# Second half's rows moved behind the modulation pieces in the opening, with four further pieces ahead of its turning

**Profile.** The page is one execution under the profiler, slowest core; times in us unless marked ns, Lnnn a source line. Parts: engine busy times, 40 slices in busy tenths (PEclk is TensorE's granted clock), DMA queues, the critical chain, the costliest instruction groups (busy, mean ns, idle before and its releaser), DMA issues. The chain is left out here.

```text
span 3969.1 us, 41921 instructions
## 1 busy us (share of the span) xinstructions
PE 3755.4 (95%) x16120; PEld 1717.6 (43%) x16120; DVE 2663.4 (67%) x3492; ACT 919.8 (23%) x1769; POOL 640.2 (16%) x497
## 2 busy tenths in 40 slices
PE   8999978999998999996999999899988999999998
PEld 4444433333333444442333333444576444444443
DVE  6978877888884787886888887355443343344676
ACT  3154322111112134422111111333342100000000
POOL 2000312111110000042111111000120022222541
PEclk9999998999999999998999999999999999999999
DMA  8110358999996401066899997311011111111454
GB/s 325 66 43 0 123 218 329 352 347 351 353 338 224 175 0 43 1 239 262 345 350 355 348 347 249 96 37 32 11 41 65 43 43 43 43 47 49 175 206 165
DMA packets 170965, 682.51 MB, mean 172 GB/s; under 512 B 16784, under 2 KB 62480, under 8 KB 121360
## 3 DMA queue, kind: packets, MB, share of 16 engines
q1 hardware_dynamic: 161264, 646.27, 43.1%
q0 software_dynamic: 9504, 33.56, 3.4%
HBM read 637.83 MB, written 41.94 MB: 171 GB/s over the span
## 5 line engine op out<-in xcount | busy, mean ns | idle before, releaser
L2165 PE MATMUL ps<-w_raw,h_act 128*64 128x512 f32 x2048 | 450.9, 592 | 1.3 <-ACT h_act L2283 1.3
L2220 PE MATMUL ps<-w_down,h_act 128*128 128x512 f32 x960 | 417.2, 592 | 0.6 <-DVE h_act L2407 0.6
L2165 PE MATMUL ps<-w_t,h_act 128*64 128x512 f32 x1536 | 342.0, 594 | 0.0
L3901 PE MATMUL ps<-h_act,arena_two 128*128 128x512 f32 x704 | 313.2, 592 | 1.8 <-ACT h_act L514 1.0
L1103 DVE SCALAR_TENSOR_TENSOR y<-y,par_one 128x1024 f32<-128x1024 f32 x240 | 307.5, 1281 | 3.3
L2220 PEld LDWEIGHTS ps<-w_down,h_act 128*128 128x128 f32 x960 | 180.1, 190 | 217.6 <-issue 215.2
L2165 PEld LDWEIGHTS ps<-w_raw,h_act 128*64 128x64 f32 x2048 | 147.5, 137 | 291.4 <-issue 289.8
L704 PE MATMUL ps<-h_act,arena_a 128*128 128x512 f32 x512 | 228.0, 605 | 11.5 <-ACT h_act L940 7.3
L3901 PE MATMUL ps<-arena_two 128*128 128x512 f32 x528 | 237.3, 592 | 0.0
L2743 PE MATMUL ps<-h_act,arena_two 128*128 128x512 f32 x544 | 235.1, 592 | 1.2 <-DVE h_act L525 1.0
L2139 POOL DMA_INDIRECT x_rows<-h_act,idx x30 | 136.8, 4560 | 575.9 <-DVE h_act L2453 575.9
(11 more groups left out here) (534 smaller groups left out, 5921.9 us busy)
## 6 DMA issues: line engine op xcount, KB each, us to landing
w_raw<-in_w_gate SPq DMA_DIRECT2D x128, 1024.0 KB, 7.5
w_raw<-in_w_up SPq DMA_DIRECT2D x128, 1024.0 KB, 9.9
w_down<-in_w_down SPq DMA_DIRECT2D x128, 1024.0 KB, 8.1
arena_two<-in_ffn_w_down SPq DMA_DIRECT2D x44, 1024.0 KB, 4.8
arena_two<-in_ffn_w_up SPq DMA_DIRECT2D x22, 1024.0 KB, 5.0
arena_b<-in_w_ada SPq DMA_DIRECT2D x32, 512.0 KB, 5.7
arena_two<-in_w_in SPq DMA_DIRECT2D x21, 512.0 KB, 3.7
arena_two<-x_rows SPq DMA_DIRECT2D x20, 512.0 KB, 7.1
```

Of the source, the lines that this page charges most:

```text
L2165: last = nc.tensor.matmul(out[w * TOK:(w + 1) * TOK, :], left[:, k, :], right[:, w, k, :], start=begins and k == 0, stop=k == KH1 - 1, ski ...
L2220: last = nc.tensor.matmul(ps[:, 4 + i, :], hidT[:, k * P:(k + 1) * P], down[:, c, k % 2, i * HALF:(i + 1) * HALF], start=(k == 0), stop=(k ...
L3901: last = nc.tensor.matmul(ps[:, q % 8, :], left[:, k, :], right[k], start=k == 0, stop=k == KH - 1)
```

**Timings so far.**

| what | value |
|---|---|
| time, median of 3 | 3972.92 us (3968.2 to 3978.95) |
| profiled execution, its own time | 3971.21 us |
| its span | 3969.1 us |
| granted TensorE clock, mean | 0.977 |
| TensorE busy | 3755.4 us (95%) |
| VectorE busy | 2663.4 us (67%) |
| ScalarE busy | 919.8 us (23%) |
| GpSimd busy | 640.2 us (16%) |
| first turning of the second half starts | 57.91 us |
| products of the second half start | 62.56 us |
| latent products start | 90.10 us |

**Task.**

```python
c_act = jax.nn.silu(c)
for l in range(DEPTH):
    mod = jnp.einsum('bd,dk->bk', c_act, w_ada[l]) + b_ada[l]
    shift1, scale1, gate1, shift2, scale2, gate2 = [m[:, None, :] for m in jnp.split(mod, N_MOD, axis=-1)]
    h = rms_norm(x, norm1_g[l]) * (1.0 + scale1) + shift1
    proj = jnp.einsum('bsd,dk->bsk', h, w_in[l])
    ...
    x = x + gate1 * mix
    h2 = rms_norm(x, norm2_g[l]) * (1.0 + scale2) + shift2
    x = x + gate2 * expert_choice_ffn(h2, w_router[l], w_gate[l], w_up[l], w_down[l])
```

**Modification.** The loads of the second half's row tiles move from between the pieces to behind the sixteenth; their squares move behind the last copy of the first half, their scalings behind the last piece. The 32 following pieces come in the order of vectors 3, 2, 5, 4 in the first block. The first four of them are loaded right behind the second half's rows and added on VectorE ahead of the copies of the turned second half; nine more are added where nine were added before.

```diff
-SECOND_ROWS_BEFORE = {8: 4, 10: 5, 12: 6, 14: 7}
-SECOND_ROWS_BEHIND = {10: 4, 12: 5, 14: 6, 15: 7}
 FIRST_WEIGHTS_BEFORE = {2: 0, 4: 1}
-EARLY_PIECES = 9
+EARLY_PIECES = (4, 9)
@@ Opening.sync
         for n in range(mod.n_pieces):
-            if n in SECOND_ROWS_BEFORE:
-                rows([SECOND_ROWS_BEFORE[n]])
             if n in FIRST_WEIGHTS_BEFORE:
                 weights(FIRST_WEIGHTS_BEFORE[n])
             mod.load(sp, n)
+        rows(range(4, QT))
         sp.dma_start(core.two[:], a["par_two"]).then_inc(self.two_loaded, 16)
@@ Opening.vector
         for n in range(mod.n_pieces):
             mod.add(dve, n)
-            if n in SECOND_ROWS_BEHIND:
-                scale(SECOND_ROWS_BEHIND[n])
+        for t in range(4, QT):
+            scale(t)
@@ mix_one, sync
                     opening.sync(sp, ...)
+                    sp.wait_ge(turned, KD)
+                    for n in range(EARLY_PIECES[0]):
+                        mod.load(sp, n)
                     load_later(sp, core, ar, a, l, entry, 2)
...
                 mod.load_bias(sp)
                 sp.wait_ge(turned, 2 * KD)
-                for n in range(mod.n_pieces):
+                for n in range(0 if opening is None else EARLY_PIECES[0], mod.n_pieces):
                     mod.load(sp, n)
@@ mix_one, scalar
                         keep_turned(0, k, OPENING_BANKS[k])
-                        if k >= 4:
-                            square_and_root(k)
+                    for t in range(4, QT):
+                        square_and_root(t)
                     for k in range(0, KD, 2):
                         act.wait_ge(turned, KD + k + 1)
                         keep_turned(1, k, OPENING_BANKS[4 + k % 4])
@@ mix_one, vector
+                def early(when):
+                    for _ in range(EARLY_PIECES[when]):
+                        mod.add(dve, pieces[0])
+                        pieces[0] += 1
...
                 nc.vector.memset(y[:, 1:, PAD + S:], 0.0).then_inc(edged, 1)
                 if opening is not None:
+                    early(0)
                     for k in range(1, KD, 2):
                         dve.wait_ge(turned, KD + k + 1)
                         nc.vector.tensor_scalar(h[:, k, HALF:], ...).then_inc(kept_dve, 1)
...
                 if opening is not None:
-                    for _ in range(EARLY_PIECES):
-                        mod.add(dve, pieces[0])
-                        pieces[0] += 1
+                    early(1)
                 gate(0)
@@ block_one
-        second = [(l, 3), (l, 4)] if l == 0 else [(DEPTH, 2), (DEPTH, 5)]
-        mod = Modulation(core, a, [(l, 2), (l, 5)] + second, ...)
+        rows = [(l, 3), (l, 2), (l, 5), (l, 4)] if l == 0 else [(l, 2), (l, 5), (DEPTH, 2), (DEPTH, 5)]
+        mod = Modulation(core, a, rows, ...)
```

More of the change, by code:

```diff
@@ L4267, in block_one @@
             opening = Opening(core, a, first, held, ar.y[:, 0, :], ar.y[:, KC, PAD:PAD + S], together.take(*Opening.NAMES))
-        second = [(l, 3), (l, 4)] if l == 0 else [(DEPTH, 2), (DEPTH, 5)]
-        mod = Modulation(core, a, [(l, 2), (l, 5)] + second, [ar.x[:, i, :] for i in range(4)], [ar.x[:, 4 + i, :] for i in range(4)],
+        rows = [(l, 3), (l, 2), (l, 5), (l, 4)] if l == 0 else [(l, 2), (l, 5), (DEPTH, 2), (DEPTH, 5)]
+        mod = Modulation(core, a, rows, [ar.x[:, i, :] for i in range(4)], [ar.x[:, 4 + i, :] for i in range(4)],
                          together.take(*Modulation.names(4)))
```

**Predicted.** The prediction took TensorE to bound the start of the first block, gapless from 29.84 us save 0.64 us. Its sum was 3972.9 plus 3.7 (later products) plus 1 (clock), given as 3977.5 us, range 3969 to 3984.

**Outcome.** The edit hardly moved the run time (+0.14%).

The changed kernel takes 3975.31 us (median of 19 runs, 3970.88 to 3982.92), the kernel before 3970.92 us in as many runs (3964.65 to 3978.95). The ratio is 1.0014 with a 95% interval of 1.0008 to 1.0020: 3.2 to 7.9 us slower, 5.6 us in the middle. (The two medians lie 4.4 us apart; the ratio is taken from all runs, not from the medians.) The profiled execution of the changed kernel has a span of 3972.9 us, 3.8 us over that of before.

What follows compares the result with a forecast made beforehand.

Steps and rivals of the forecast that it cites:

- a small loss: Whole kernel: 3977.5 us forecast against 3972.9 us before.
- within 0.3%: Whole kernel: a time within 0.3% of the kernel before, chance 0.93; faster 0.02, slower 0.05.
- 3.7 us for the later products: Second half's products: start at 66.2 us (57.7 plus 0.2, 4.9 and 3.4) against 62.56, 3.7 us later.
- Pieces ahead of the copies: Second half's turning: VectorE's four pieces, about 1.2 us each, precede the bank-emptying copies, so TensorE's last three turnings wait.
- No late turning: Second half: last gain near 50 us, last scaling ends at 57 to 58, turning starts about where it did, 57.9.
- The chain of four squares: ScalarE behind the last gain: four squares, each about 1.4 us with its root; last scaling some 7 us behind the gain.
- VectorE's four pieces of saved work fall into its idle time: After the second half's products: VectorE's saved work wins nothing, as latents, later convolutions and attention run at TensorE's pace.
- The two idle gaps and the clock: Around the short turnings: two TensorE idle gaps may lower the clock; one third chance of some 3 us adds 1.
- The rival by which the clock stays at half through the products behind the turning: First 27 us of products at half clock and early loads delaying later ones: 3985.5 us; chance of slower by over 0.3%, 0.05.
- Nothing later gives it back: Latents, later convolutions and attention run at TensorE's pace, so the 3.7 us delay stays to the end.

**Why the prediction was right.**

**The forecast of a small loss came out.** It was 3977.5 us, 4.6 over the 3972.92 us known then, and "within 0.3%" (its terms, 3.7 us for the later products and 1 us for the clock, add up to 3977.6). Measured were 3975.31 us, and 5.6 us more than before (ratio 1.0014, interval 1.0008 to 1.0020). The main cause is that TensorE starts the second half's products 4.73 us later (67.29 against 62.56 us), in two parts. The turning of the second half starts 1.46 us later, because the rows' squares now wait behind the last gain; and from its start to the first product it takes 3.27 us longer (7.92 against 4.65 us), because VectorE adds four pieces ahead of the copies that empty the PSUM banks which TensorE turns into.

**Pieces ahead of the copies: right, and the larger part.** The forecast said that four pieces ahead of VectorE's copies of the turned blocks would hold up the banks and so TensorE. The trace has the copies at 63.90 us instead of 58.99 and a new wait of 1.32 us inside the turning. With the pieces behind the copies and all else as changed, the products started at 64.07 us, 3.2 earlier. With the pieces as the only part of the change, they started at 64.45 us, 1.9 later than before. Part of the delay is hidden when the scaling ends early, since VectorE then starts the pieces over 1 us before TensorE turns (56.54 against 57.72 us).

**No late turning: wrong by 1.5 us, and made up by another term.** The forecast put the last gain near 50 us, the last scaling at 57 to 58 us, and so the turning where it was. The gain came at 52.0 us, the scaling ended at 59.3 and the turning started at 59.37. The mis-sized term is GpSimd, which makes the gains. The forecast took only its waits for VectorE away, some 3 us; they did go (3.06 us before, none after), but its 31 operations up to the last gain took 21.9 us together instead of 20.4. That is not the steps of the position angles (0.85 us alone, up to 1.87 us beside VectorE's pieces), which lost 2.7 us to VectorE here and 3.0 before; it is the small operations of the gains, of which four took 1.05 to 1.24 us instead of 0.19, a loss of 3.9 us against 2.1. The chain of four squares, 5.6 us long behind the gain, was sized rightly. With the squares put back between the copies the wait for the scaling was gone and the products started 2.5 us earlier than in the changed kernel. That the sum still came near is luck: of the 1.6 us by which the scaling was later than put down (59.3 against 57.7), the four pieces gave 0.4 back (4.5 us, not 4.9), and the 66.2 us forecast for the products became 67.3; the 1 us put down for the clock, which cost nothing at this place, filled the gap.

**"VectorE's four pieces of saved work fall into its idle time": the step that failed.** The forecast counted the four pieces added early as work saved later. There was no saved work ahead of the first gate. The change adds four pieces early and nine more in the old place, thirteen in all, where the kernel before adds nine. So the first gate (VectorE's first step on the convolution's result) ran at 85.78 us instead of 79.56 and the first latent scaling (its copy of the first latent products, which TensorE transposes next) at 105.80 instead of 100.39. This is a second path, 5.4 us late where TensorE is 4.7 us late. Before, the scaling was done 0.7 us ahead of the transposes that need it (101.46 against 102.13 us); in the changed kernel it is done just in time (106.86 against 106.92), so the lateness hides behind TensorE's own; with the pieces behind the copies it came out as a new wait of 2.65 us at the latents, and that kernel stayed 1.0014 over before. Moving the pieces did not pay until the nine were cut to five as well: then the wait was gone and the ratio 1.0002 (0.9993 to 1.0011). That rests on the wait more than on the times, whose intervals overlap.

**The two idle gaps and the clock: right in kind, not in place.** The granted clock averaged 0.68 between 58 and 63 us, mixing the 2.4 and the 1.2 GHz levels, after TensorE had waited 2.25 us, but the wait for VectorE covered what it cost. A loss of 1.7 us in the profiled execution came later: at the eight products that sum the gate vectors, 5.37 us instead of 3.67, with a granted clock of 0.51 between 149 and 152 us in the changed kernel and 1.00 there before. These come and go: a kernel with squares, copies and the number of pieces put back as before had 5.37 us at that place too, one with only the pieces moved behind the copies had 3.67. It is not put down to the change. The Trainium skill, page TensorE: Matmul & The Clock Gate, section "What's actually happening", says that the monitor behind the gate runs freely and does not start with the kernel; the two values at one place with the same 2.34 us wait before it are in keeping with that, though no run here shows the monitor. The rival by which the clock stays at half through the products behind the turning did not come: they took 27.70 us, as before.

**Nothing later gives it back: right up to the end of attention.** Comparing the start of the same TensorE instruction in the two traces, the changed kernel lags by 4.7 to 4.8 us until 143 us, 6.5 to 6.6 us from the summing products to 440 us, 6.2 at 455 us and then, nearly everywhere, between 2.9 and 5.6 us, with 3.9 at the end. What moved it back and forth there was not traced; kernels of the experiments wander by 2 to 5 us in the same stretches, whatever their start.

With all three undone (squares between the copies, pieces behind them, nine pieces ahead of the first gate) the kernel took 3972.20 against 3972.32 us, ratio 0.9999 (0.9990 to 1.0008). TensorE was 0.44 us ahead up to 143 us. That is all that the new load order was worth there: TensorE had only 0.64 us of waiting to give.

**What to carry to other kernels.**

Filling an idle stretch of an engine that executes in order works only if the filler stands in the order ahead of what ends the stretch: here VectorE was idle for 14.41 us, but the pieces were placed behind that wait, in front of the four copies that TensorE needed next. Count the work ahead of each later hand-over as well; four pieces added early and none taken away later made a second path that was as late as the first and came to light only when the first was mended. Work pressed together on one engine can slow another: VectorE's pieces ended 13 us earlier, and four of GpSimd's operations of 0.19 us took over 1 us beside them, where two had before. Before a producer is sped up, look how long its consumer waits: sixteen pieces that ended 13 us earlier could win TensorE no more than the 0.64 us it had waited.

**What the runs showed of the hardware.**

- GpSimd's 128x256 operation with a scalar took 0.85 us alone and up to 1.87 us beside 128x1024 products of VectorE with two inputs, and its 128x1 operations 0.19 us alone and up to 1.24 us beside them; VectorE's own pieces took 1.22 us apart from it and up to 1.73 us beside it.
- The same 32 transposes took 3.66 to 3.71 us at a granted clock of 1.00 and 5.38 us, at 0.57 between 60 and 64 us, in one execution of a kernel that had the same 2.55 us wait before them as a kernel with 3.71.
- A wait of 2.65 us in the latents was followed by a lower granted clock in both kernels that had it: 0.66 and 0.71 between 105 and 110 us, against 1.00 in the six others.
